# Layer 1: vector 10 of the conditioning is weighed on VectorE instead of summed on TensorE, with two weight slabs in other ring places

## The chip, the cores and the metric

The kernel runs on one core of a Trainium2 chip. Its time is the device time of one execution, in microseconds (us). The median of three runs is given, and one more execution was taken with the hardware profiler. All times below are in us unless marked otherwise, counted from the start of the profiled span.

## The reference

Two layers work on 256 tokens of width 1024. In each layer a mixer (attention and, in layer 0, convolution) and a mixture of experts (MoE) are applied one after the other, each to a normalised and modulated input:

```
c_act = silu(c)
for layer in range(2):
    mod = c_act @ w_ada[layer] + b_ada[layer]            # six vectors of 1024
    sh1, sc1, g1, sh2, sc2, g2 = split(mod, 6)
    h = rmsnorm(x, mix_norm_g[layer]) * (1 + sc1) + sh1
    y = even_mixer(h) if layer == 0 else odd_mixer(h)
    x = x + g1 * y
    h = rmsnorm(x, ffn_norm_g[layer]) * (1 + sc2) + sh2
    x = x + g2 * hierarchical_moe(h)                      # 32 experts, 2 per token
```

The twelve condition vectors (six a layer) are numbered 0 to 11. Layer 1 has vector 6 (sh1), 7 (sc1), 8 (g1), 9 (sh2), 10 (sc2) and 11 (g2). Each is the product of the one row `c_act` (1024) with a 1024x1024 slab of `w_ada`. The odd mixer of layer 1 projects h to q, k and v, has eight heads of differential attention (two score matrices a head, softmax of each, their difference times v, a norm over the head), and an output projection. All weights of all 32 experts are read in both layers: the kernel gathers each expert's tokens into 32 slots.

## The kernel before

All weights go through one ring in SBUF (`RINGT`) with four places of 32 KB a partition, 4 MB each. SyncE issues the loads one after the other from one queue, in the order in which they are written in the program. Each load has a wait ahead of it: for the semaphore that says that the last occupant of its place has been read. A load that waits holds up all that stand behind it. `head_slabs` and `mid_slabs` list the fixed slabs ahead of the experts of layer 0 and of layer 1, with their ring place and the semaphore that frees it; an expert slab is two units of 2 MB.

Ahead of the experts of layer 1 come, in this order: the projection weights of q (`odd_in` 0, place 1), k (`odd_in` 1, place 2) and v (`odd_in` 2, place 0), then vector 8 (place 3), vector 9 (place 1, when q is projected), the output projection (`odd_out`, place 3, when vector 8 has been weighed), vector 10 (place 2, when k is projected) and vector 11 (place 0, when v is projected). `load_experts(1)` issues vector 11 between the first expert units: two in place 1 as soon as vector 9 is weighed, two in place 2 as soon as vector 10 is summed, then vector 11, one unit beside the ring (`EXTRA`) after the last scores, one in place 3 after half of the output projection, one after all of it, and two in place 0 after the two halves of vector 11's sums (semaphores `ada_half` and `ada_summed`). From there on the expert units follow as the experts before them are computed, up to the end of the kernel.

There are two ways in which a condition vector is computed. `modulation_sums(n)` does it on TensorE: 32 matmuls with `c_act` as a narrow stationary operand (64 records in the trace). `weigh(n, lo, hi)` does it on VectorE: eight instructions, one for each eighth of the slab, that multiply 128x1024 weights with a column of `c_act` and add them to `ROWS`; then `add_rows(n)` sums `ROWS` over the partitions on TensorE with a few matmuls against ones. There is one `ROWS`, so `weigh(9)` waits for `add_rows(8)`. The lists `WEIGHTED` and `ADA_ORDER` say which vector goes which way: before, 8 and 9 are weighed and 10 is summed on TensorE. `take_modulation(n)` on VectorE then makes the shift or scale columns out of the sums.

Each engine works through its own written order. On TensorE, in layer 1's mixer: 16 projections of q and k (u = 0 to 15) with the head sums of their norms and `add_rows(8)` ahead of u = 14; then `project_values(0)`, `project_values(1)` in two halves (FORE and AFT) with `scores(0)` and `scores(1)` between, `add_rows(9)`, half of `project_values(2)`; then for each head h: the three transposes of its probabilities (line 2163), the mean for the norm of head h-1, `scores(h+2)`, filler work (value projections in heads 0 to 2, `modulation_sums(10)` in head 3, parts of the output projection from head 3 on), and the product with v. On VectorE: the q and k tiles (line 1488), with the weighing of vector 8 in u = 8 to 11 and the start of vector 9's in u = 14 and 15, the rest of vector 9's, `biased(0)` and `biased(1)` (scores plus bias and their maximum, line 1509), `take_modulation(9)`, and for each head h: the division and difference that make the probabilities (lines 1528 to 1538), `biased(h+2)`, `head_out(h-1)` (line 1518), and in head 3 `take_modulation(10)`. The transposes of head h wait for the difference of head h (`diff_ready`). ScalarE does the exponentials and copies out of PSUM; GpSimd builds one bias table a head (line 677).

After the heads come the rest of the output projection, the router's logits, the sums of vector 11, and the experts (lines of `quad`, whose matmuls carry line 1553, as nearly all do: the helper `mm`).

Of the kernel before, what the change touches and what calls it, by code (L numbers as in the profile page):

```python
# [36 lines left out]
def build_trunk(nc, x, c, w_ada, b_ada, mix_norm_g, ffn_norm_g, even_w_in, conv_b_glu, conv_dw, conv_dw_b,  # L37
# [33 lines left out]
    with ctx:  # L71
# [142 lines left out]
        rows_summed = sem("rows_summed")  # L214
# [4 lines left out]
        ada_ready = sem("ada_ready")  # L219
# [96 lines left out]

        ADA_ORDER = (0, 1, 2, 6, 3, 7, 4, 5, 10, 11)
        WEIGHTED = (8, 9)
        ADA_BANK = (4, 5, 4, 5, 5, 3, 5, 4, 7, 4, 6, 5)
# [11 lines left out]
        def ada(n, at):  # L331
            if n in WEIGHTED:
# [6 lines left out]
        mid_slabs = [("odd_in", 0, 1, proj_done, 26), ("odd_in", 1, 2, proj_done, 34), ("odd_in", 2, 0, proj_done, 38),  # L339
                     ada(8, 3), ada(9, 1), ("odd_out", 0, 3, wout_done, 8), ada(10, 2), ada(11, 0)]  # L340
        TURNS = [(1, 2, 0, 3), (1, 2, 0, 3)]
# [103 lines left out]
        def _(sp):  # L445
# [50 lines left out]
            def load_experts(L):  # L496
# [6 lines left out]

                for k in range(2):
                    if L == 0:
                        sp.wait_ge(*head_slabs[occupant(MOE0[0] + k)][3:])
                    else:
                        sp.wait_ge(*mid_slabs[occupant(MOE0[1] + k) - MID0][3:])
                    load_first(k, 1)
                    load_first(k + 1, 0)  # L510
# [22 lines left out]
                else:  # L533
                    sp.wait_ge(out_half, 2)
                    load_first(3, 1)
                    sp.wait_ge(wout_done, 8)
                    load_first(4, 0)
                    sp.wait_ge(ada_half, 2)
# [454 lines left out]
        def _(dve):  # L993
# [17 lines left out]
            def take_modulation(n):  # L1011
                L, j = divmod(n, 6)
                st = 2 * L + j // 3
                if j % 3 < 2:

                    if n in COPIED:
                        dve.wait_ge(ada_copied, copies_by(n))
                        sums, picked = PART[:, PART_SLOT[n], :], PART[:, 0, :].rearrange("p (k q) -> p k q", k=KD)
                    else:
                        if n == 9:  # L1020
                            dve.wait_ge(rows_summed, 2)
                        else:
                            dve.wait_ge(ada_summed, sums_by(n))
                        sums, picked = PS[:, ADA_BANK[n], 0:256], PICK
# [439 lines left out]
            def weigh(n, lo, hi):  # L1464

                s = slab_index("ada", n)
                for k in range(lo, hi):
                    if k == 0:
                        dve.wait_ge(slab_in[SPOT[s]], landed(s, 0))
                        if n == 9:  # L1470
                            dve.wait_ge(rows_summed, 1)
                        ins = v.tensor_scalar(ROWS, wide(s)[:, k, :], CCOL[:, 1, k:k + 1], None, ALU.mult)
# [41 lines left out]
            def head_out(h):  # L1514
                dve.wait_ge(o_rstd, h + 1)
                if h == 0:
                    dve.wait_ge(first_tile_read, 1)
                v.scalar_tensor_tensor(out=HT[:, h, :], in0=PS[:, 3, 0:S], scalar=CV2[:, 23:24], in1=RSo[0][:, :],
                                       op0=ALU.mult, op1=ALU.mult).then_inc(o_out, 1)

            biased(0)
            biased(1)
            take_modulation(9)
            for h in range(NH):
# [17 lines left out]
                if h:  # L1542
                    head_out(h - 1)
                if h == 3:
                    take_modulation(10)
# [5 lines left out]
        def _(pe):  # L1551
# [16 lines left out]
            def modulation_sums(n, lo=0, hi=KD):  # L1568

                s = slab_index("ada", n)  # L1570
                if lo == 0:
                    slab_ready(s)
                    if n == 10:
                        pe.wait_ge(cond_in_place, 2)
                    if n in (3, 5):
                        pe.wait_ge(ada_copied, copies_by({3: 6, 5: 7}[n]))
                    elif n > 1:
                        pe.wait_ge(ada_ready, {2: 1, 6: 2, 7: 3, 4: 4, 10: 10, 11: 11}[n])
                cond = CREP if n in ADA_HEAD else CREP1
# [560 lines left out]
            head_sums(15)  # L2140
            project_values(0, AFT)
            project_values(1, FORE)
            scores(0)
            project_values(1, AFT)
            scores(1)
            pe.wait_ge(qk_rstd, 16)
            add_rows(9)
            project_values(2, FORE)
# [9 lines left out]
            for h in range(NH):  # L2158
# [14 lines left out]
                if h == 2:  # L2173
                    project_values(3, AFT)
                if h == 3:
                    pe.wait_ge(v_out, 4)
                    modulation_sums(10)
                if h in early:
# [52 lines left out]
```

## Time and profile before

| | |
|---|---|
| median of three runs | 1240.05 us (1239.18 to 1240.52) |
| profiled execution | 1239.45 us, its span 1237.7 us |
| TensorE matmuls | 897.7 us busy, 73% of the span |
| VectorE | 336.3 us, 27% |
| ScalarE | 165.3 us, 13% |
| GpSimd | 23.7 us, 2% |
| transfers | 490.06 MB, mean 396 GB/s |
| mean granted clock of TensorE | 0.874 of full speed |

The profile is of one execution. A busy time is the sum over the instructions of an engine; matmuls are pipelined, so the end of a row can lie a little behind the start of the next. In a timeline row the first number is the start, the second the length of one instruction or of a merged run of equal ones (x and their count); a matmul in f32 is recorded more than once. In brackets stands how long the engine had been idle just before, and whose work released it. The granted clock is a share of full speed: 1.00 is 2.4 GHz, 0.50 is 1.2 GHz. The transfer share is the mean busy share of the 16 transfer engines; 1 means that they never rest.

### The profile page before, as it was taken

Reading aid. Unit: us, or ns where it says so; the run is one execution under the profiler, and the core shown is the slowest. Engines: PE = TensorE matmul, PEld = TensorE weight load, DVE = VectorE, ACT = ScalarE, POOL = GpSimd, SP = SyncE. Lnnn points to the kernel's source line nnn. Section 1 sums busy time; section 2 is a strip of 40 time slices with the busy share of each in tenths; the row PEclk is TensorE's granted clock in tenths of the full one; section 3 lists DMA queues with packets and bytes.
Section 4 is the critical chain, followed back from the end, with each engine's and each line's share of the span. In section 5 each row is a group of like instructions: output and inputs, shape, how many; then the busy total and the mean of one; then the engine's idle time right before and its main releaser. Section 6 shows DMA issues by size and latency. Waiting matters only on the chain.

```text
span 1237.7 us, 14514 instructions
## 1 busy us (share of the span) xinstructions
PE 897.7 (73%) x6018; PEld 438.2 (35%) x6018; DVE 336.3 (27%) x871; ACT 165.3 (13%) x394; POOL 23.7 (2%) x70
## 2 busy tenths in 40 slices
PE   6999999566484746556799999967465566665747
PEld 5767553121221312121278555533121222121312
DVE  2297344121211111111133653521111111212111
ACT  1103431000000000000043253400000000000000
POOL 1001100000000000000000100000000000000000
PEclk9999999787777978787999999989787877888779
DMA  9999989999999999999995837899999999999996
GB/s 341 371 410 409 411 343 421 427 428 428 426 430 428 427 430 426 430 426 429 409 409 221 318 138 316 363 425 427 429 428 427 427 429 427 429 427 429 427 423 266
DMA packets 63339, 490.06 MB, mean 396 GB/s; under 512 B 7842, under 2 KB 8243, under 8 KB 40755
## 3 DMA queue, kind: packets, MB, share of 16 engines
q1 hardware_dynamic: 59584, 486.59, 94.7%
q10 hardware_dynamic: 3698, 2.66, 0.7%
q8 instruction: 42, 0.69, 0.2%
q14 instruction: 15, 0.11, 0.0%
HBM read 488.19 MB, written 1.05 MB: 395 GB/s over the span
## 4 chain that ended last, share of the span: by engine, by line
DMA 51%; PE 38%; SPq 5%; DVE 3%; ACT 1%; issue 1%; POOL 0%; DVEq 0%
PE psum L1553 38%; DMA weight_ring<-in_moe_w_down 18%; DMA weight_ring<-in_moe_w_gate 18%; DMA weight_ring<-in_moe_w_up 14%; SPq L483 2%; DMA weight_ring<-in_w_ada 1%; SPq L584 1%; SPq L492 1%; SPq L475 1%; PE psum L1644 1%; DVE h_or_mix_T L1085 0%; DMA x_tokens<-in_x 0%; SPq L583 0%; DVE phase_region L1055 0%; DVE ada_partials L1477 0%
## 5 line engine op out<-in xcount | busy, mean ns | idle before, releaser
L1553 PE MATMUL psum<-weight_ring,h_or_mix_T 128*32 128x512 f32 (+1 forms) x2240 | 382.4, 708 | 228.4 <-DMA weight_ring<-in_moe_w_gate 140.0
L1553 PEld LDWEIGHTS psum<-weight_ring,h_or_mix_T 128*32 128x32 f32 (+1 forms) x2240 | 119.4, 135 | 473.5 <-issue 471.7
L1553 PE MATMUL psum<-weight_ring,ada_partials 128*32 128x512 f32 x1024 | 141.0, 709 | 81.6 <-DMA weight_ring<-in_moe_w_down 76.5
L1553 PE MATMUL psum<-phase_region 128*128 128x128 f32 (+5 forms) x816 | 153.9, 351 | 3.8 <-DVE x_tokens L1317 1.3
L1553 PEld LDWEIGHTS psum<-phase_region 128*128 128x128 f32 (+2 forms) x816 | 98.2, 188 | 76.4 <-issue 55.4
L1553 PE MATMUL psum<-h_or_mix_T,weight_ring 128*128 128x256 f32 (+1 forms) x528 | 115.0, 374 | 2.8 <-DVE h_or_mix_T L1085 2.7
L1553 PEld LDWEIGHTS psum<-h_or_mix_T,weight_ring 128*128 128x128 f32 x528 | 97.3, 190 | 17.5 <-issue 3.1
L1553 PEld LDWEIGHTS psum<-weight_ring,ada_partials 128*32 128x32 f32 x1024 | 39.2, 127 | 171.2 <-issue 162.3
L1381 DVE TENSOR_TENSOR phase_region<-psum,gate_rows 128x512 f32<-128x512 f32 x32 | 22.1, 692 | 232.9 <-PE psum L1553 232.9
L1368 DVE SCALAR_TENSOR_TENSOR phase_region<-phase_region,psum 128x512 f32<-128x512 f32 x16 | 11.0, 686 | 236.1 <-ACT phase_region L899 236.1
L1373 DVE SCALAR_TENSOR_TENSOR ada_partials<-phase_region,psum 128x512 f32<-128x512 f32 x16 | 16.8, 1050 | 205.8 <-PE psum L1553 205.8
L899 ACT ACTIVATE phase_region<-psum 128x512 f32<-128x512 f32 x16 | 9.6, 597 | 460.5 <-PE psum L1553 460.5
L885 ACT ACTIVATE h_or_mix_T<-psum,shift,scale 128x128 f32<-128x128 f32 x56 | 21.1, 456 | 297.4 <-PE psum L1553 297.4
L1317 DVE TENSOR_TENSOR x_tokens<-psum,x_tokens 128x512 f32<-128x512 f32 x72 | 49.3, 690 | 23.7 <-PE psum L1553 23.7
L1145 DVE SCALAR_TENSOR_TENSOR phase_region<-phase_region,conv_taps 128x256 f32<-128x256 f32 x120 | 48.1, 477 | 0.0
L1553 PE MATMUL psum<-weight_ring,phase_region 128*32 128x256 f32 (+1 forms) x640 | 31.1, 348 | 2.1 <-DMA weight_ring<-in_w_ada 2.1
L1553 PEld LDWEIGHTS psum<-weight_ring,phase_region 128*32 128x32 f32 x640 | 19.4, 114 | 13.1 <-DMA weight_ring<-in_w_ada 3.6
L1307 DVE TENSOR_SCALAR h_or_mix_T<-psum,scale,shift 128x128 f32<-128x128 f32 x56 | 19.1, 403 | 10.2 <-PE psum L1553 9.9
L1488 DVE SCALAR_TENSOR_TENSOR phase_region<-psum,small_cols,phase_region 128x256 f32<-128x256 f32 x16 | 7.7, 484 | 48.0 <-ACT phase_region L963 48.0
L1477 DVE SCALAR_TENSOR_TENSOR ada_partials<-weight_ring,cond_cols,ada_partials 128x1024 f32<-128x1024 f32 x14 | 18.2, 1299 | 0.4
L677 POOL TENSOR_SCALAR phase_region<-neg_distance 128x384 f32<-128x384 f32 x8 | 6.0, 752 | 553.4 <-DVE phase_region L1488 522.1
L940 ACT ACTIVATE phase_region<-phase_region,expert_onehot 128x128 f32<-128x128 f32 (+1 forms) x32 | 14.1, 443 | 8.7 <-DVE expert_onehot L1512 8.7
(211 smaller groups left out, 478.2 us busy)
## 6 DMA issues: line engine op xcount, KB each, us to landing
weight_ring<-in_moe_w_up SPq DMA_DIRECT2D x64, 2048.0 KB, 20.1
weight_ring<-in_moe_w_down SPq DMA_DIRECT2D x64, 2048.0 KB, 19.8
weight_ring<-in_moe_w_gate SPq DMA_DIRECT2D x62, 2048.0 KB, 20.1
weight_ring<-in_w_ada SPq DMA_DIRECT2D x10, 3072.0 KB, 20.3
weight_ring<-in_odd_w_in SPq DMA_DIRECT2D x6, 2048.0 KB, 24.9
weight_ring<-in_w_ada SPq DMA_DIRECT2D x10, 1024.0 KB, 22.3
weight_ring<-in_w_ada SPq DMA_DIRECT2D x4, 2048.0 KB, 17.1
weight_ring<-in_even_w_in SPq DMA_DIRECT2D x3, 2048.0 KB, 22.2
```

The source lines that it names most:

```text
L475: sp.dma_start(dst, src).then_inc((slab_in, rest_in)[half][SPOT[n]], 16)
L483: sp.dma_start(region(n, half).rearrange("p (e n) -> p e n", e=1), src[L, :, bass.ds(quad * WIDE + (k % 2 * 2 + half), 1), :]).then_inc(fi ...
L492: sp.dma_start(by_quarter(EXTRA if first else region(n, half)), src[L, :, quad * WIDE:(quad + 1) * WIDE, at:at + QUARTER]).then_inc(extra_ ...
L885: a.activation(XT[:, buf, k, :], PS[:, 2 + k // 4, (k % 4) * P:(k % 4 + 1) * P], ACT.Identity, scale=SCALE[:, stage, k:k + 1], bias=SHIFT[ ...
L940: ins = a.activation(v, v, ACT.Exp, bias=STo[:, h % 2, 4 + k:5 + k], accum_out=STo[:, h % 2, 8 + k:9 + k])
L1145: ins = v.scalar_tensor_tensor(out=CACC[:, b, :], in0=src, scalar=tap, in1=CACC[:, b, :], op0=ALU.mult, op1=ALU.add)
L1307: v.tensor_scalar(XT[:, buf, k, :], PS[:, 2 + k // 4, (k % 4) * P:(k % 4 + 1) * P], SCALE[:, stage, k:k + 1], SHIFT[:, stage, k:k + 1], AL ...
L1317: v.tensor_tensor(xs, PS[:, 4 + t, :], xs, ALU.add).then_inc(x_added, 1)
L1373: v.scalar_tensor_tensor(out=HID[:, :, :].rearrange("p k q -> p q k"), in0=TH[:, :].rearrange("p (q k) -> p q k", k=KF), scalar=0.5, in1=P ...
L1381: v.tensor_tensor(YS[:, h * HALF:(h + 1) * HALF], PS[:, 6 + h, :], GATE[:, 1, h * HALF:(h + 1) * HALF], ALU.mult).then_inc(y_ready, 1)
L1477: ins = v.scalar_tensor_tensor(out=ROWS, in0=wide(s)[:, k, :], scalar=CCOL[:, 1, k:k + 1], in1=ROWS, op0=ALU.mult, op1=ALU.add)
L1553: return pe.matmul(out_, lhsT, rhs, start=first, stop=last, **kw)
```

## The change

Vector 10 goes from `ADA_ORDER` to `WEIGHTED`. Its slab takes ring place 3 when vector 8 has been weighed; the output projection's slab takes place 2 when k is projected. VectorE weighs vector 10 in pieces: two instructions ahead of `biased(0)`, one ahead of `biased(1)`, two at the end of head 0, two at the end of head 1, one at the end of head 2. As there is one `ROWS`, the first of them waits for `add_rows(9)`, and `add_rows(9)` moves on TensorE from behind `scores(1)` to behind `project_values(0, AFT)`. `modulation_sums(10)` leaves head 3; `add_rows(10)` stands in head 4, and `take_modulation(10)` moves from head 3 to head 4. The expert units that went to place 2 after vector 10's sums and those that went to place 3 after the output projection swap their times of issue.

```diff
--- before.py
+++ after.py
@@ -314,8 +314,8 @@
 
         fills = {0: 3, 1: 4}
 
-        ADA_ORDER = (0, 1, 2, 6, 3, 7, 4, 5, 10, 11)
-        WEIGHTED = (8, 9)
+        ADA_ORDER = (0, 1, 2, 6, 3, 7, 4, 5, 11)
+        WEIGHTED = (8, 9, 10)
         ADA_BANK = (4, 5, 4, 5, 5, 3, 5, 4, 7, 4, 6, 5)
         JOIN_BANK = {2: 4, 5: 4, 8: 7, 11: 5}
         COPIED = (2, 6, 7, 5, 11)
@@ -337,7 +337,7 @@
                       ("even_in", 2, 0, proj_done, 18), ada(2, 1), ada(6, 2), ada(3, 3),
                       ada(7, 1), ada(4, 2), ("even_out", 0, 0, wout_done, 4), ada(5, 3)]
         mid_slabs = [("odd_in", 0, 1, proj_done, 26), ("odd_in", 1, 2, proj_done, 34), ("odd_in", 2, 0, proj_done, 38),
-                     ada(8, 3), ada(9, 1), ("odd_out", 0, 3, wout_done, 8), ada(10, 2), ada(11, 0)]
+                     ada(8, 3), ada(9, 1), ada(10, 3), ("odd_out", 0, 2, wout_done, 8), ada(11, 0)]
         TURNS = [(1, 2, 0, 3), (1, 2, 0, 3)]
         ATTN = NPAIR * P
         EVEN_COLS = (slice(3 * ATTN, 3 * ATTN + 2 * CONV), slice(2 * ATTN, 3 * ATTN), slice(0, 2 * ATTN))
@@ -501,7 +501,7 @@
                     else:
                         load_unit(L, k, half, 0)
 
-                for k in range(2):
+                for k in ((0, 1), (0, 3))[L]:
                     if L == 0:
                         sp.wait_ge(*head_slabs[occupant(MOE0[0] + k)][3:])
                     else:
@@ -531,10 +531,9 @@
                     sp.wait_ge(ada_summed, sums_by(5))
                     load_first(4, 0)
                 else:
-                    sp.wait_ge(out_half, 2)
-                    load_first(3, 1)
-                    sp.wait_ge(wout_done, 8)
-                    load_first(4, 0)
+                    for k in range(1, 3):
+                        sp.wait_ge(*((out_half, 2), (wout_done, 8))[k - 1])
+                        load_first(k, 2 - k)
                     sp.wait_ge(ada_half, 2)
                     load_first(2, 1)
                     sp.wait_ge(ada_summed, sums_by(11))
@@ -1017,8 +1016,8 @@
                         dve.wait_ge(ada_copied, copies_by(n))
                         sums, picked = PART[:, PART_SLOT[n], :], PART[:, 0, :].rearrange("p (k q) -> p k q", k=KD)
                     else:
-                        if n == 9:
-                            dve.wait_ge(rows_summed, 2)
+                        if n in WEIGHTED:
+                            dve.wait_ge(rows_summed, n - 7)
                         else:
                             dve.wait_ge(ada_summed, sums_by(n))
                         sums, picked = PS[:, ADA_BANK[n], 0:256], PICK
@@ -1467,8 +1466,8 @@
                 for k in range(lo, hi):
                     if k == 0:
                         dve.wait_ge(slab_in[SPOT[s]], landed(s, 0))
-                        if n == 9:
-                            dve.wait_ge(rows_summed, 1)
+                        if n > 8:
+                            dve.wait_ge(rows_summed, n - 8)
                         ins = v.tensor_scalar(ROWS, wide(s)[:, k, :], CCOL[:, 1, k:k + 1], None, ALU.mult)
                     else:
                         if k == ADA_FIRST:
@@ -1518,7 +1517,9 @@
                 v.scalar_tensor_tensor(out=HT[:, h, :], in0=PS[:, 3, 0:S], scalar=CV2[:, 23:24], in1=RSo[0][:, :],
                                        op0=ALU.mult, op1=ALU.mult).then_inc(o_out, 1)
 
+            weigh(10, 0, 2)
             biased(0)
+            weigh(10, 2, 3)
             biased(1)
             take_modulation(9)
             for h in range(NH):
@@ -1541,7 +1542,9 @@
                     biased(h + 2)
                 if h:
                     head_out(h - 1)
-                if h == 3:
+                if h < 3:
+                    weigh(10, (3, 5, 7)[h], (5, 7, 8)[h])
+                if h == 4:
                     take_modulation(10)
             head_out(NH - 1)
             moe(1)
@@ -1570,12 +1573,12 @@
                 s = slab_index("ada", n)
                 if lo == 0:
                     slab_ready(s)
-                    if n == 10:
+                    if n == 11:
                         pe.wait_ge(cond_in_place, 2)
                     if n in (3, 5):
                         pe.wait_ge(ada_copied, copies_by({3: 6, 5: 7}[n]))
                     elif n > 1:
-                        pe.wait_ge(ada_ready, {2: 1, 6: 2, 7: 3, 4: 4, 10: 10, 11: 11}[n])
+                        pe.wait_ge(ada_ready, {2: 1, 6: 2, 7: 3, 4: 4, 11: 11}[n])
                 cond = CREP if n in ADA_HEAD else CREP1
                 for k in range(lo, hi):
                     if k == ADA_FIRST:
@@ -2139,12 +2142,12 @@
             project_values(0, FORE)
             head_sums(15)
             project_values(0, AFT)
+            pe.wait_ge(qk_rstd, 16)
+            add_rows(9)
             project_values(1, FORE)
             scores(0)
             project_values(1, AFT)
             scores(1)
-            pe.wait_ge(qk_rstd, 16)
-            add_rows(9)
             project_values(2, FORE)
 
             def head_mean(h):
@@ -2172,9 +2175,8 @@
                     project_values(3, FORE)
                 if h == 2:
                     project_values(3, AFT)
-                if h == 3:
-                    pe.wait_ge(v_out, 4)
-                    modulation_sums(10)
+                if h == 4:
+                    add_rows(10)
                 if h in early:
                     for u, blocks in enumerate(early[h]):
                         if blocks:
```

## Rows read from the trace of the kernel before

**Rows 1.** Windows: engines' busy us (instructions), TensorE's granted clock, transfer share, GB/s.
```profile
720.00:732.00 12.00, 11.72 (x49) 6.30 (x48) 6.54 (x32) 7.32 (x25) 1.02 (x2) 1.00 0.00 1
...
790.00:808.00 18.00, 18.00 (x156) 7.04 (x156) 5.94 (x18) 3.50 (x6) 0.00 (x0) 1.00 1.02 431
```

**Rows 2.** Timeline of SyncE's issue queue, 600 to 840: start, length, line, transfer.
```profile
683.05 0.37 SPq L457 DMA_DIRECT2D weight_ring<-in_odd_w_out  x1
...
706.37 31.21 SPq L492 DMA_DIRECT2D weight_ring<-in_moe_w_gate  x3
...
784.69 2.06 SPq L483 DMA_DIRECT2D weight_ring<-in_moe_w_up  x2
```

**Rows 3.** Timeline of VectorE, 680 to 710: start, length; idle before, releaser.
```profile
680.43 2.60 DVE L1477 SCALAR_TENSOR_TENSOR ada_partials<-weight_ring,cond_cols,ada_partials 128x1024 f32<-128x1024 f32 x2
...
698.16 8.19 DVE L1477 SCALAR_TENSOR_TENSOR ada_partials<-weight_ring,cond_cols,ada_partials 128x1024 f32<-128x1024 f32 x6
...
709.02 0.29 DVE L1509 CUSTOM_DVE_ANT_0 phase_region<-psum,phase_region 128x128 f32<-128x128 f32 x1 [1.36 <-PE psum L1553]
```

**Rows 4.** Timeline of TensorE, 683 to 714, the queue around `add_rows(9)`.
```profile
683.17 1.96 PE L1553 MATMUL psum<-ada_partials,ones 128*128 128x512 f32 x4 [0.25 <-DVE ada_partials L1477]
...
696.60 7.03 PE L1553 MATMUL psum<-weight_ring,h_or_mix_T 128*128 128x512 f32 x16
703.56 0.93 PE L1553 MATMUL psum<-phase_region 64*128 64x128 f32 x8
...
708.05 0.93 PE L1553 MATMUL psum<-phase_region 64*128 64x128 f32 x8
708.90 0.64 PE L1553 MATMUL psum<-ada_partials,ones 128*32 128x256 f32 x8
...
713.23 0.55 PE L2163 MATMUL psum<-ident,phase_region 128*128 128x128 f32 x3
```

**Rows 5.** Timeline of TensorE, heads 1 to 5: transposes, and vector 10's sums.
```profile
718.75 0.49 PE L2163 MATMUL psum<-ident,phase_region 128*128 128x128 f32 x3
...
725.07 0.49 PE L2163 MATMUL psum<-ident,phase_region 128*128 128x128 f32 x3
...
731.38 0.49 PE L2163 MATMUL psum<-ident,phase_region 128*128 128x128 f32 x3
...
733.50 3.66 PE L1553 MATMUL psum<-weight_ring,neg_tri_and_one 128*32 128x256 f32 x64
...
741.28 0.49 PE L2163 MATMUL psum<-ident,phase_region 128*128 128x128 f32 x3
...
746.95 0.55 PE L2163 MATMUL psum<-ident,phase_region 128*128 128x128 f32 x3 [0.64 <-DVE phase_region L1538]
```

**Rows 6.** Timeline of VectorE, heads 0 to 5.
```profile
714.68 0.29 DVE L1509 CUSTOM_DVE_ANT_0 phase_region<-psum,phase_region 128x128 f32<-128x128 f32 x1 [1.51 <-PE psum L1553]
...
717.18 0.75 DVE L1538 SCALAR_TENSOR_TENSOR phase_region<-phase_region,expert_onehot 128x128 f32<-128x128 f32 x2
...
737.23 0.60 DVE L1025 TENSOR_TENSOR phase_region<-psum,own_column 128x256 f32<-128x256 f32 x1 [1.82 <-PE psum L1553]
...
738.60 0.17 DVE L1528 RECIPROCAL expert_onehot<-expert_onehot 128x4 f32<-128x4 f32 x1
...
743.52 0.29 DVE L1509 CUSTOM_DVE_ANT_0 phase_region<-psum,phase_region 128x128 f32<-128x128 f32 x1 [3.25 <-PE psum L1553]
...
748.83 0.29 DVE L1509 CUSTOM_DVE_ANT_0 phase_region<-psum,phase_region 128x128 f32<-128x128 f32 x1 [1.94 <-PE psum L1553]
```

**Rows 7.** Timeline of TensorE, expert stages: groups of 64 after idle time.
```profile
340.50 10.02 PE L1553 MATMUL psum<-weight_ring,h_or_mix_T 128*32 128x512 f32 x64 [10.01 <-DMA weight_ring<-in_moe_w_gate]
...
817.33 7.07 PE L1553 MATMUL psum<-weight_ring,ada_partials 128*32 128x512 f32 x64 [1.74 <-ACT phase_region L903]
...
1087.97 8.35 PE L1553 MATMUL psum<-weight_ring,h_or_mix_T 128*32 128x512 f32 x64 [5.97 <-DMA weight_ring<-in_moe_w_up]
```

**Rows 8.** Windows of 1 us: granted clock as work resumes at 852.30.
```profile
852.00:853.00 1.00, 0.70 (x4) 0.23 (x8) 0.00 (x0) 0.00 (x0) 0.00 (x0) 0.50 1.00 426
```

## The prediction

> **What bounds the kernel now.** I read the page's slices first: transfers run at full rate nearly everywhere but for a hole in the attention of layer 1. The windows view gives the hole and what follows: no transfers between 720 and 732, and from 790 on a full stream again [rows 1]. So the end is set by when that last stream can start, and nothing before it is short of bandwidth. The issue queue says what starts it: each load waits for a place in the ring, and the last place before the stream comes with the sums of condition vector 11, at 784.69 [rows 2]. Everything issued before that finds idle transfer time. The chain of waits shows what 784.69 hangs on: for the attention of layer 1 it names almost only TensorE, with short VectorE and ScalarE links between heads. A microsecond lost on that chain between 696 and 784 is therefore a microsecond at the end; a load that comes earlier in the hole gains nothing by itself.
>
> **The change part by part.** I call T(h) the start of the transposes of head h on TensorE. Before, T(0) to T(5) are 713.23, 718.75, 725.07, 731.38, 741.28 and 746.95 [rows 4, 5].
>
> *The early sum of vector 9.* `add_rows(9)` waits until VectorE has weighed all of vector 9, which ends at 698.16 + 8.19 = 706.35 [rows 3]. Before, TensorE came to it only after `scores(1)`, at 708.90, and did not wait [rows 4]. Now it stands behind `project_values(0, AFT)`, whose end is 696.60 + 7.03/2 = 700.1 (the row holds it and `project_values(1, FORE)`, equal halves). TensorE takes its queue in order, so `project_values(1)`, `scores(0)` and `scores(1)` all stand behind this wait, and VectorE's `biased(0)` and `biased(1)` wait for those. VectorE cannot be sooner: its 8 weighings run back to back. `add_rows(8)` shows the hand-over: VectorE ends at 680.43 + 2.60 = 683.03, TensorE starts at 683.17 [rows 3, 4], 0.14. So: start 706.49; the sum 0.6 (its row: 0.64, overlapping the next); `project_values(1, FORE)` 3.5; `scores(0)` and `project_values(1, AFT)` 708.05 − 703.56 = 4.5. `scores(1)` starts at 706.49 + 0.6 + 3.5 + 4.5 = 715.1 instead of 708.05: **+7.0**. From there to T(0) the chain is the old one: `biased(1)` waits for TensorE [rows 3], then vector 9 is taken and head 0 divided. The first three weighings of vector 10 (about 3.4 together) lie beside this wait: VectorE would otherwise wait for `scores(0)` and `scores(1)`. If TensorE did not stall, they would cost up to those 3.4.
>
> *The clock after the stall.* TensorE idles 6.4 there. The trace has 39 groups of 64 matmuls in the expert stages that came after an idle time of 5.4 to 11.1; all were slower than the 7.07 of the group after 1.74 idle: 8.35 to 10.02, mean 9.2 [rows 7]; the granted clock was 0.50, that is 1.2 GHz, at their start [rows 8]. Price: 1.3 to 2.95; I take the mean, **+2.2**, as the matmuls behind the stall are dense and fill more than that time. If the clock holds it is 0; below nothing it can't be.
>
> The Trainium skill, "TensorE: Matmul & The Clock Gate", section "What's actually happening", says it as a rule that speaks against this change: the slow clock is the default, and only activity releases it. The rows agree, 39 times of 39. By the rule alone the stall costs its length and then half speed; by the rows the second part is the 2.2 already in the sum.
>
> *The weighings between heads.* A weighing takes 8.19/6 = 1.37 in the row of six [rows 3], beside GpSimd's bias tables; alone 2.60/2 = 1.30. I take 1.37. They stand between `head_out(h-1)` and the division of head h+1, for which TensorE waits with T(h+1). Is VectorE ahead far enough? T(4) to T(5) was such a VectorE-bound step: 5.67, TensorE idle 0.64 before T(5) [rows 5]. From T(4) to the first bias of the next scores were 743.52 − 741.28 = 2.24, from T(5) 748.83 − 746.95 = 1.88 [rows 5, 6]; the 0.36 between is a wait for ScalarE that is gone when TensorE comes late. So VectorE's own loop is 5.67 − 0.36 = 5.31, TensorE's 725.07 − 718.75 − 0.36 = 5.96. Slack 0.65, weighings 2.73:
> T(0) to T(1): before, VectorE's division ended at 717.18 + 0.75 = 717.93 [rows 6], 4.70 after T(0); now 4.70 + 0.05 + 2.73 = 7.48 instead of 5.52, +1.96.
> T(1) to T(2): 5.31 + 2.73 = 8.04 instead of 6.32, +1.72.
> T(2) to T(3), one weighing: 6.68 instead of 6.31, +0.37.
> Together **+4.05**. From below: hidden by TensorE, 0; from above: added whole, 5 × 1.37 = 6.9.
>
> The Trainium skill, "SBUF — State Buffer", section "Who interferes with whom", says that a VectorE instruction with two SBUF inputs and a GpSimd one that reads SBUF block each other whole. Each weighing pair now meets one bias table. The before shows the pair at 1.37 instead of 1.30, so an estimate from that is 0.1 to 0.2 a head, already in the 1.37; blocking for a whole bias table in each of three heads would add about another microsecond.
>
> *Vector 10's sums leave TensorE.* `modulation_sums(10)`, 64 recorded matmuls of 3.66 in head 3 [rows 5], goes; T(3) to T(4) falls from 9.90 to TensorE's 5.96: **−3.95**. What is late next there is TensorE itself.
>
> *Taking vector 10 in head 4.* Four small matmuls (0.6) lie in TensorE's idle time. On VectorE `take_modulation(10)`, 738.60 − 737.23 = 1.37 [rows 6], moves from beside the 3.66 in head 3 to head 4, which was VectorE-bound: **+1.37**. Hidden it would be 0.1, as TensorE idled 0.64 and gets 0.6 more work.
>
> *The swapped slabs.* Vector 10's slab is issued at the old out-projection's turn, 683.05 [rows 2], and finds idle transfers; it is wanted from 707. The out-projection is issued some 10 later, wanted in head 3. Ring place 3 comes free with the last weighing, about 2 before T(3), at 741 to 743; the old place 2 came free in time for the issue that ends at 706.37 + 31.21 = 737.6 [rows 2]. The later loads (8 MB, about 20 at the rate of rows 1) still end long before the experts. The first gate and up quarters that now wait for the output projection are 2 MB each in an empty stream; I cost all this at 0, covered by the idle time of the transfers. Without that cover it would be 3 to 5.
>
> Sum: 7.0 + 2.2 + 4.05 − 3.95 + 1.37 = **+10.7**. On the profiled execution (1239.45, span 1237.7) that is 1250.15; the median of the runs is 0.6 above it, so about **1250.8**. After T(5) nothing of the change is left on the chain, so I expect the shift unchanged at 784.69.
>
> **The rivals.**
> *The clock holds.* Against: 39 of 39. For: those idle times followed sparser work, here dense projections precede. 8.5, so 1248.5.
> *The weighings hide behind TensorE's filler*, as TensorE was busy in all but 0.6 of heads 1 to 4: then 4.05 falls away and 10.7 becomes 6.7, 1246.7. Against: the slack of 0.65 against 2.73.
> *Faster.* Place: `add_rows(9)`. If TensorE reaches it after 706.35, nothing stalls, and with VectorE's idle time taking the weighings the change is worth the 3.66 of `modulation_sums(10)`: 1236.4. It decides at the point where the projections before it end later than the weighings, 6.4 later than the rows say. For: before, it came 2.5 after them. Against: the new place in the queue.
> *Worse:* collisions with the bias tables, or loads that come too late for the first quarters; 3 more, 1254.
>
> **How the numbers follow.** Forecast 0.63 (own range 1249 to 1252.5); the clock holds 0.12; hidden weighings 0.10; faster 0.06; worse 0.09. The range 1246 to 1253 leaves out the faster case, most of the worse one and little else. About 0.2% (2.5) is what a measurement of this kernel can tell from no change. Faster 0.06; within it 0.04, for a hidden weighing together with a shorter stall; slower 0.90.
>
> **What would show it.** TensorE idle about 6.4 before the 128x256 matmuls of `add_rows(9)`, released by VectorE, and a granted clock of 0.50 behind it; `scores(1)` about 9 later; TensorE idle of 1.5 to 2 before T(1) and T(2), released by VectorE; T(3) to T(4) near 6; the issue now at 784.69 at about 795. The prediction is wrong if TensorE doesn't stall there, if T(5) is less than 7 late, or if the last issue is shifted by clearly less than T(5).

## The result, and the profile after

The changed kernel takes 1251.74 (median of 4 runs, 1248.36 to 1253.59) against 1239.62 (median of 4) for the kernel before: ratio 1.0100, 95% interval 1.0088 to 1.0112. It is slower by 12.1; 1250.8 was forecast, within 1246 to 1253.

The profiled execution is the fastest of the four (1248.36, span 1246.4), so its times are read from a mark inside it. Up to SyncE's issue of vector 9's slab the two programs run the same work; that issue is at 659.21 before and at 658.23 after. I call this the zero of a profile, and every shift below is a time from the zero, less the same before. This is the timeline of TensorE after, in layer 1's attention, the counterpart of [rows 4, 5]:

```profile
695.62 3.60 PE L1556 MATMUL psum<-weight_ring,h_or_mix_T 128*128 128x512 f32 x8
705.50 1.08 PE L1556 MATMUL psum<-ada_partials,ones 128*32 128x256 f32 x8 [6.29 <-DVE ada_partials L1476]
706.51 5.75 PE L1556 MATMUL psum<-weight_ring,h_or_mix_T 128*128 128x512 f32 x8
712.20 0.93 PE L1556 MATMUL psum<-phase_region 64*128 64x128 f32 x8
...
716.68 0.93 PE L1556 MATMUL psum<-phase_region 64*128 64x128 f32 x8
...
721.87 0.55 PE L2166 MATMUL psum<-ident,phase_region 128*128 128x128 f32 x3 [0.63 <-DVE phase_region L1539]
...
728.99 0.55 PE L2166 MATMUL psum<-ident,phase_region 128*128 128x128 f32 x3 [1.44 <-DVE phase_region L1539]
...
736.97 0.55 PE L2166 MATMUL psum<-ident,phase_region 128*128 128x128 f32 x3 [1.86 <-DVE phase_region L1539]
...
737.88 1.58 PE L1556 MATMUL psum<-phase_region 64*128 64x128 f32 x8
739.39 4.68 PE L1556 MATMUL psum<-weight_ring,h_or_mix_T 128*128 128x512 f32 x8
...
744.56 0.49 PE L2166 MATMUL psum<-ident,phase_region 128*128 128x128 f32 x3
...
750.87 0.49 PE L2166 MATMUL psum<-ident,phase_region 128*128 128x128 f32 x3
...
757.91 0.55 PE L2166 MATMUL psum<-ident,phase_region 128*128 128x128 f32 x3 [1.71 <-DVE phase_region L1539]
...
793.65 3.66 PE L1556 MATMUL psum<-weight_ring,neg_tri_and_one 128*32 128x256 f32 x64
```

TensorE ends `project_values(0, AFT)` at 699.2 and starts the sum of vector 9 at 705.50, after 6.29 of idle time whose releaser is VectorE's weighing (`ada_partials`). The next projection takes 5.75 where its twin took 3.60. The idle times before the transposes at 728.99, 736.97 and 757.91 (1.44, 1.86, 1.71) are released by line 1539, the division of the head: VectorE is late there. The 3.66 of vector 10's sums is gone from head 3. The last row, vector 11's sums, gives the ring its last place. Counted from the zeros it is 11.93 late against the same row in TensorE's timeline before:

```profile
782.70 3.66 PE L1553 MATMUL psum<-weight_ring,neg_tri_and_one 128*32 128x256 f32 x64
```

The windows of 1 us after show the granted clock (third column from the end), as [rows 8] do before:

```profile
703.00:704.00 1.00, 0.00 (x0) 0.00 (x0) 1.00 (x1) 0.00 (x0) 0.00 (x0) 0.93 1.01 406
704.00:705.00 1.00, 0.00 (x0) 0.00 (x0) 0.96 (x2) 0.00 (x0) 0.00 (x0) 0.50 0.79 315
...
706.00:707.00 1.00, 1.00 (x9) 0.49 (x2) 0.28 (x1) 0.00 (x0) 0.00 (x0) 0.50 0.43 66
...
710.00:711.00 1.00, 1.00 (x3) 0.51 (x2) 0.00 (x0) 0.00 (x0) 0.00 (x0) 0.66 1.00 410
...
738.00:739.00 1.00, 1.00 (x8) 0.74 (x8) 0.00 (x0) 0.88 (x3) 0.00 (x0) 0.50 0.03 8
```

TensorE did nothing from 699.2 to 705.50; the granted clock fell to half (1.2 GHz) late in the microsecond from 703 and rose again in the microsecond from 710. It fell once more, at 738, with TensorE busy, and was back in the microsecond from 741: that is why `scores(4)` takes 1.58 and the projection behind it 4.68 instead of 0.93 and 3.70.

This is the timeline of VectorE after, the counterpart of [rows 3, 6]:

```profile
697.17 8.18 DVE L1476 SCALAR_TENSOR_TENSOR ada_partials<-weight_ring,cond_cols,ada_partials 128x1024 f32<-128x1024 f32 x6
706.72 0.75 DVE L1471 TENSOR_SCALAR ada_partials<-weight_ring,cond_cols 128x1024 f32<-128x1024 f32 x1 [1.36 <-PE psum L1556]
...
713.17 0.29 DVE L1508 CUSTOM_DVE_ANT_0 phase_region<-psum,phase_region 128x128 f32<-128x128 f32 x1 [4.38 <-PE psum L1556]
...
724.63 2.72 DVE L1476 SCALAR_TENSOR_TENSOR ada_partials<-weight_ring,cond_cols,ada_partials 128x1024 f32<-128x1024 f32 x2
...
732.59 2.74 DVE L1476 SCALAR_TENSOR_TENSOR ada_partials<-weight_ring,cond_cols,ada_partials 128x1024 f32<-128x1024 f32 x2
```

The weighings of vector 9 end at 705.35, 0.15 ahead of the sum. The first weighings of vector 10 come right behind the sum, beside TensorE's slow projection, and VectorE still idles 4.38 behind them until `scores(0)`. The pairs in heads 0 and 1 take 2.72 and 2.74, where a pair alone took 2.60 [rows 3]. In GpSimd's timeline the bias table that starts beside the pair of head 0, at 724.80, takes 1.47 (line 676); without weighings between heads (e2, below) the same table takes 0.51. So in head 0 it is mostly GpSimd that is held up.

This is the issue queue after, the counterpart of [rows 2], and in a second block the same queue before. The first row of each block is the zero, the last the output store:

```profile
658.23 0.37 SPq L457 DMA_DIRECT2D weight_ring<-in_w_ada  x1
...
682.07 0.37 SPq L457 DMA_DIRECT2D weight_ring<-in_w_ada  x1
...
742.60 0.34 SPq L483 DMA_DIRECT2D weight_ring<-in_moe_w_up  x1
...
804.04 6.21 SPq L483 DMA_DIRECT2D weight_ring<-in_moe_w_down  x3
...
835.41 1.97 SPq L483 DMA_DIRECT2D weight_ring<-in_moe_w_up  x4
...
1241.13 3.16 SPq L601 DMA_DIRECT2D out<-x_tokens  x4
```

```profile
659.21 0.37 SPq L457 DMA_DIRECT2D weight_ring<-in_w_ada  x1
...
793.08 6.21 SPq L483 DMA_DIRECT2D weight_ring<-in_moe_w_down  x3
...
824.46 2.06 SPq L483 DMA_DIRECT2D weight_ring<-in_moe_w_up  x4
...
1230.77 3.16 SPq L602 DMA_DIRECT2D out<-x_tokens  x4
```

Place 3 comes free at 742.6. The issues at 804.04 and 835.41 are 11.94 and 11.93 late, counted from the zeros, so the shift of vector 11's sums goes whole into the last stream. Behind that this one execution ends sooner: from the issue of the store to the end of the span it takes 5.3 instead of 6.9, and the stream 0.6 less, so its end, counted from the zeros, is only 9.7 late (its span is 8.7 longer). The next profile doesn't repeat that: there (e0) the sums are 11.65 late and the end 11.16.

### The profile page after: what moved, and what is told of

It reads as the page before. It is cut to its first block, busy times and chain, and to the rows that moved or that the text cites. A ratio compares the mean times of both kernels' runs of the same rounds, so it can differ in the third digit from the quotient of the medians.

```text
span 1246.4 us, 14410 instructions
## 1 busy us (share of the span) xinstructions
PE 897.5 (72%) x5962; PEld 437.0 (35%) x5962; DVE 345.7 (28%) x879; ACT 165.1 (13%) x394; POOL 25.6 (2%) x70
## 4 chain that ended last, share of the span: by engine, by line
DMA 51%; PE 38%; DVE 4%; SPq 4%; ACT 1%; issue 1%; POOL 0%; DVEq 0%
PE psum L1556 38%; DMA weight_ring<-in_moe_w_down 18%; DMA weight_ring<-in_moe_w_gate 18%; DMA weight_ring<-in_moe_w_up 14%; SPq L483 2%; DMA weight_ring<-in_w_ada 2%; DVE ada_partials L1476 1%; SPq L492 1%; SPq L475 1%; SPq L473 0%; DVE phase_region L1508 0%; DVE phase_region L1539 0%; PE psum L1647 0%; PE psum L2166 0%; DVE h_or_mix_T L1084 0%
## 5 line engine op out<-in xcount | busy, mean ns | idle before, releaser
L1476 DVE SCALAR_TENSOR_TENSOR ada_partials<-weight_ring,cond_cols,ada_partials 128x1024 f32<-128x1024 f32 x21 | 27.4, 1306 | 0.6
```

Source lines behind the costliest of these rows:

```text
L1476: ins = v.scalar_tensor_tensor(out=ROWS, in0=wide(s)[:, k, :], scalar=CCOL[:, 1, k:k + 1], in1=ROWS, op0=ALU.mult, op1=ALU.add)
```

## The experiments

All edits are to the changed kernel, unless said otherwise. The table gives, from one profile each, the shifts of T(0) to T(5), of vector 11's sums and of the end of the span, all counted from the zeros, and the median of the runs with its ratio to the kernel before on the same chip.

```
                          T(0)  T(1)  T(2)  T(3)  T(4)  T(5)  sums11  end     median   ratio (95%)
changed kernel           +9.62 +11.22 +12.88 +14.16 +10.57 +11.94 +11.93  +9.68  1251.74  1.0100 (1.0088-1.0112)
e0 the same again        +9.04 +10.64 +12.30 +12.58  +8.64 +10.01 +11.65 +11.16  1250.31  1.0090 (1.0077-1.0104)
e1 no stall              -0.01  +1.07  +2.66  +4.26  +2.27  +3.29  +3.28  +3.34  1242.43  1.0027 (1.0015-1.0039)
e8 e1 again              +0.01  +1.09  +2.68  +4.29  +2.30  +3.32  +3.32  +3.26  1242.70  1.0017 (1.0008-1.0026)
e9 e1, idle filled       +0.01  +1.09  +2.68  +4.29  +2.31  +3.32  +3.32  +3.55  1244.24  1.0035 (1.0022-1.0049)
e2 no head weighings     +9.86  +9.86  +9.86  +9.86  +6.27  +7.63  +7.62  +7.37  1246.72  1.0064 (1.0050-1.0077)
e3 stall filled          +7.04  +8.64 +10.30 +11.58  +8.00  +9.37  +9.36  +9.64  1249.61  1.0086 (1.0072-1.0100)
e6 stall, heads filled   +7.03  +8.63 +10.30 +10.58  +6.63  +8.00  +9.64 +10.00  1248.11  1.0067 (1.0053-1.0081)
e7 the stall alone       +9.33  +9.33  +9.33  +9.33  +9.33  +9.33  +9.32  +9.41  1249.44  1.0078 (1.0064-1.0091)
e5 the slabs alone        0.00   0.00  -0.01  -0.01   0.00   0.00  -0.01  +0.27  1240.50  1.0006 (0.9997-1.0015)
e4 earlier weighings     +0.29  +0.29  +0.92  +0.57  -2.28  -2.46  -2.46  -2.71  1236.21  0.9975 (0.9965-0.9986)
```

**e0, the yardstick.**

> The changed kernel again, unaltered, as the yardstick for the three that follow. Theory (TensorE stalls 6.4 at the early sum of vector 9, the granted clock falls behind it, and the five weighings between heads delay the transposes): 1250 to 1253, a stall of 6.3 and a granted clock of 0.50 behind it again, and a second fall of the clock near head 2 as in the first profile (738 to 741). Rival (the weighings alone make the loss): the same time; this run doesn't tell them apart.

The median is 1250.31. The stall (6.29) and the fall of the clock behind it are there again. The second fall is too, but in head 5. This is the timeline of TensorE there:

```profile
706.13 1.08 PE L1556 MATMUL psum<-ada_partials,ones 128*32 128x256 f32 x8 [6.29 <-DVE ada_partials L1476]
...
756.60 0.55 PE L2166 MATMUL psum<-ident,phase_region 128*128 128x128 f32 x3 [1.72 <-DVE phase_region L1539]
...
757.51 1.31 PE L1556 MATMUL psum<-phase_region 64*128 64x128 f32 x8
758.75 4.97 PE L1556 MATMUL psum<-weight_ring,h_or_mix_T 128*128 128x512 f32 x8
```

**e7, the stall alone.** One part of the change in the kernel before:

```diff
             project_values(0, AFT)
+            pe.wait_ge(qk_rstd, 16)
+            add_rows(9)
             project_values(1, FORE)
...
             scores(1)
-            pe.wait_ge(qk_rstd, 16)
-            add_rows(9)
```

> The kernel before with one part of the change alone: the sum of vector 9's rows moves from behind scores(1) to behind project_values(0, AFT). Vector 10 stays on TensorE, the slabs stay. Theory: TensorE idles 6.3 there, the granted clock falls, T(0) is 9.0 to 9.9 late and stays so to the end: 1248.5 to 1249.5. Rival (the weighings make the loss): 1239.5 to 1241.

The median is 1249.44. Every T is 9.33 late, and the end 9.41: nothing of the stall is taken back. TensorE's timeline shows the wait and, far behind it, the old head 3:

```profile
707.27 1.08 PE L1553 MATMUL psum<-ada_partials,ones 128*32 128x256 f32 x8 [6.29 <-DVE ada_partials L1477]
...
723.35 0.55 PE L2163 MATMUL psum<-ident,phase_region 128*128 128x128 f32 x3 [0.63 <-DVE phase_region L1538]
...
743.62 3.66 PE L1553 MATMUL psum<-weight_ring,neg_tri_and_one 128*32 128x256 f32 x64
```

**e1, the stall undone**, with all eight weighings between heads:

```diff
             project_values(0, AFT)
-            pe.wait_ge(qk_rstd, 16)
-            add_rows(9)
             project_values(1, FORE)
...
             scores(1)
+            pe.wait_ge(qk_rstd, 16)
+            add_rows(9)
...
-            weigh(10, 0, 2)
             biased(0)
-            weigh(10, 2, 3)
             biased(1)
...
-                if h < 3:
-                    weigh(10, (3, 5, 7)[h], (5, 7, 8)[h])
+                if h < 4:
+                    weigh(10, 2 * h, 2 * h + 2)
```

> The early sum of vector 9 goes back behind scores(1), and vector 10 is weighed two instructions a head at the end of heads 0 to 3. All eight weighings now lie between heads, so the stall is undone and the weighings are more. Theory: no idle TensorE before the sum, T(0) as in the kernel before (0 instead of +9.6); heads 0 to 3 at 7.5, 8.0, 8.0, 8.0 instead of 5.5, 6.3, 6.3, 9.9, and +1.4 in head 4, together +4.9: 1244.5, or 1246 if the clock falls in the heads. Rival (the weighings alone make the loss, the stall is hidden): not below the changed kernel, 1252 or more.

The median is 1242.43, 7.9 under e0 with more weighings between heads, so the rival that the weighings alone make the loss is out. T(0) is back where it was. The heads cost 3.3, less than the 4.9 expected: head 0 takes 6.6 instead of 7.5 (the first instruction of its pair takes 0.75), the loops of heads 1 to 3 came to 7.91 instead of 8.04, and head 4 costs 1.0 instead of 1.4.

```profile
708.26 0.64 PE L1554 MATMUL psum<-ada_partials,ones 128*32 128x256 f32 x8
...
712.58 0.55 PE L2164 MATMUL psum<-ident,phase_region 128*128 128x128 f32 x3
...
719.18 0.55 PE L2164 MATMUL psum<-ident,phase_region 128*128 128x128 f32 x3 [0.92 <-DVE phase_region L1537]
...
727.09 0.55 PE L2164 MATMUL psum<-ident,phase_region 128*128 128x128 f32 x3 [1.79 <-DVE phase_region L1537]
```

There is no idle time before the sum at 708.26, and TensorE waits 0.92 and 1.79 for VectorE before the transposes.

**e2, no weighings between heads.** Vector 10 is summed over three of its eight parts here; the wait for the second half of its slab moves to the third.

```diff
-                    if k < KD - 1:
+                    if k < (KD if n < 10 else 3) - 1:
...
-                if h < 3:
-                    weigh(10, (3, 5, 7)[h], (5, 7, 8)[h])
```

> The five weighings of vector 10 between heads are left out (that vector is then summed over three of its eight parts); the early sum and its stall stay. Theory: T(0) late by 9.6 as in the changed kernel, then heads 0 to 2 at TensorE's own pace (5.5, 6.3, 6.3), no second fall of the clock, -3.95 in head 3 and +1.4 in head 4: +7.0, 1246.7. Rival (TensorE's filler hides the weighings): the same as the changed kernel, 1251 to 1252. Rival (the weighings alone make the loss): near the kernel before or faster, 1236 to 1240.

The median is 1246.72, as expected to a tenth. T(0) to T(3) keep one shift, 9.86; the clock doesn't fall a second time; head 3 gives 3.59 back and head 4 takes 1.36. With the five weighings go 3.6 of the median (1250.31 − 1246.72); in that lies a second fall as e0's profile has it and this one hasn't. On the chain heads 0 to 2 add nothing here and 3.54 in e0: the weighings are not hidden.

**e3, the stall filled.**

```diff
             pe.wait_ge(qk_rstd, 16)
+            keep_warm(5, 22)
             add_rows(9)
```

> 22 idle matmuls of 128x128 on the identity (some 5.5 by the 2.27 that nine of them take at the end of the kernel) fill the stall ahead of the early sum of vector 9; all else as in the changed kernel. Theory: the sum starts when it did, the granted clock stays at 1.00 behind it, scores(1) comes 2.2 sooner: 1249.5 (1248.5 to 1250.5). If the second fall near head 2 also goes, 1.6 less again. Rival (the clock behind the stall costs nothing at the end): the same as the changed kernel, 1251 to 1252.

The median is 1249.61, where the theory put it, but chain and median differ here. The timeline shows the fill, and the sum on time behind it:

```profile
700.48 5.07 PE L1556 MATMUL psum<-ident 128*128 128x128 f32 x44
706.85 0.64 PE L1556 MATMUL psum<-ada_partials,ones 128*32 128x256 f32 x8 [1.29 <-DVE ada_partials L1476]
...
720.73 0.55 PE L2167 MATMUL psum<-ident,phase_region 128*128 128x128 f32 x3 [0.63 <-DVE phase_region L1539]
...
736.74 1.64 PE L1556 MATMUL psum<-phase_region 64*128 64x128 f32 x8
```

The granted clock stayed at 1.00 to 736, and T(0) is 7.04 late instead of 9.04 to 9.86: the clock's price on the chain is 2.0 to 2.8. The second fall came in head 2 (`scores(4)` 1.64). The sums of vector 11 are 2.3 sooner than in e0. The median is only 0.7 lower, with intervals that overlap: the times alone don't show this price.

**e6, the heads filled too.**

```diff
                    skip_group_check=True).then_inc(o_done, 1)
+                if h < 2:
+                    keep_warm(5, 5)
```

> The changed kernel with the stall filled by 22 idle matmuls and, in heads 0 and 1, five more each (1.3) in the idle time ahead of the next transposes. Theory (the second fall of the clock comes of that idle time): no granted clock under 1.00 between 700 and 757; T(5) some 1.7 sooner than with the stall filled alone; 1248 (1247 to 1249). Rival (the second fall has another cause): it is still there, 1249.6 as before.

The median is 1248.11, where the theory put it, but the profile doesn't bear out its reason: head 2 is free of the fall, and the clock fell in head 5 instead (`scores(7)` takes 1.40 behind an idle time of 1.71), so that vector 11's sums come no sooner than in e3. This profile is of the slowest of the five runs (1252.7), with the latest zero of all (662.31). Up to T(5) it has no fall, and T(5) is 8.00 late, 1.37 sooner than in e3 where 1.7 was expected: 8.00 is what the change costs at full clock.

**e5, the slabs alone**, on the kernel before: the slabs' places and the order of the first expert loads as in the change, vector 10 on TensorE.

```diff
-                     ada(8, 3), ada(9, 1), ("odd_out", 0, 3, wout_done, 8), ada(10, 2), ada(11, 0)]
+                     ada(8, 3), ada(9, 1), ada(10, 3), ("odd_out", 0, 2, wout_done, 8), ada(11, 0)]
...
```

> The kernel before with the slabs of vector 10 and of the output projection swapped and the order of the first expert loads that follows from it; vector 10 is still summed on TensorE. Theory (the loads lie in the idle time of the transfers): 1239.4, no change beyond 0.2%. Rival (the gate and up quarters that now wait for the output projection come late): 3 to 5 longer, 1242 to 1244, with TensorE waiting for a transfer in the first expert group.

The median is 1240.50 against 1239.73: ratio 1.0006, interval 0.9997 to 1.0015. The shifts are within 0.01 of nothing up to vector 11's sums. The swap costs the chain nothing, and the 3 to 5 of the rival are out: the interval leaves at most 1.9.

**e8 and e9, the spread of e1.** The seven runs of e1 lie between 1240.63 and 1244.31. e8 is e1 unaltered; e9 fills the idle time ahead of the transposes of heads 1 to 4:

```diff
                    skip_group_check=True).then_inc(o_done, 1)
+                if h == 3:
+                    pe.wait_ge(v_out, 4)
+                if h < 4:
+                    keep_warm(5 if h < 3 else 6, (3, 6, 6, 6)[h])
```

> The kernel without the stall, unaltered, once more, as the yardstick for the next and to see whether its runs spread again over 1240.6 to 1244.3. Theory (in some executions the clock falls in the heads, behind the short idle times that the weighings leave): the same spread, and a profile either without a fall (chain 3.3 later than in the kernel before) or with one (4.5 to 5.5 later).

> The same kernel with the idle time ahead of the transposes of heads 1 to 4 filled by 3, 6, 6 and 6 idle matmuls. Theory: the fills lie inside the idle time and cost nothing, the clock has less cause to fall: all runs near the lower end, median 1241 to 1241.5, and no fall in the profile unless behind head 4, which is not filled. Rival (the spread has another cause, such as the transfers): the same spread and median as the kernel without fills.

The medians are 1242.70 and 1244.24. The filled kernel isn't faster, its chain is the same to 0.01, and neither profile has a fall. The theory that falls in the heads make this spread has failed. A part of the spread lies before all this: the zero itself, with the same work ahead of it, is between 658.14 (e2) and 662.31 (e6) in the twelve profiles. Between the profiles of e1 and e8, one and the same program, the zero moves by 1.48 (658.57 and 660.05) and the span by 1.4 (1240.4 and 1241.8): nothing of that difference lies in the heads. What makes it so stays open, and so does e9's 1.5.

**e4, the same aim without the stall.**

```diff
-                if 8 <= u < 12:
-                    weigh(8, 2 * (u - 8), 2 * (u - 7))
-                if u == 13:
+                if 5 <= u < 9:
+                    weigh(8, 2 * (u - 5), 2 * (u - 4))
+                if u == 10:
                     take_modulation(8)
-                if u > 13:
-                    weigh(9, 2 * (u - 14), 2 * (u - 13))
-            weigh(9, 4, KD)
+                if 10 <= u < 15:
+                    weigh(9, max(0, 2 * (u - 11) + 1), min(KD, 2 * (u - 10) + 1))
...
-            weigh(10, 0, 2)
+            weigh(10, 0, 5)
             biased(0)
-            weigh(10, 2, 3)
+            weigh(10, 5, 7)
             biased(1)
...
-                if h < 3:
-                    weigh(10, (3, 5, 7)[h], (5, 7, 8)[h])
-                if h == 4:
+                if h == 1:
+                    weigh(10, 7, KD)
+                if h == 3:
                     take_modulation(10)
```

On TensorE `add_rows(8)` stands ahead of u = 12, `add_rows(9)` ahead of `project_values(0, AFT)`, and `add_rows(10)` in head 3, behind a wait for the fourth value tile.

> The same aim without the stall: vector 8 is weighed in u = 5 to 8 instead of 8 to 11, its sum stands ahead of u = 12, vector 9 is weighed in u = 10 to 14, its sum stands ahead of project_values(0, AFT), and vector 10 is weighed five instructions ahead of biased(0), two ahead of biased(1), one in head 1; its sum and take_modulation(10) stand in head 3. Theory: VectorE is ahead at both sums, so TensorE doesn't stall; T(0) +0.6, head 1 +0.4, head 3 -3.95 + 0.7: T(5) 2.3 sooner than in the kernel before, 1237.2. Rival (weighing on VectorE costs what it saves even so): 1239 to 1241.

The median is 1236.21: faster than the kernel before, ratio 0.9975 (0.9965 to 0.9986). The chain is 2.46 shorter, 2.3 was expected.

```profile
674.30 1.88 PE L1554 MATMUL psum<-ada_partials,ones 128*128 128x512 f32 x4
...
695.51 0.64 PE L1554 MATMUL psum<-ada_partials,ones 128*32 128x256 f32 x8
...
712.83 0.55 PE L2164 MATMUL psum<-ident,phase_region 128*128 128x128 f32 x3 [0.64 <-DVE phase_region L1537]
...
733.38 0.64 PE L1554 MATMUL psum<-ada_partials,ones 128*32 128x256 f32 x8
...
743.80 0.55 PE L2164 MATMUL psum<-ident,phase_region 128*128 128x128 f32 x3 [0.64 <-DVE phase_region L1537]
```

None of the three sums waits for VectorE (no idle time in their rows), and the waits left before a head are at most 0.64.

## Why the prediction was right, step by step

*What bounds the kernel* was right. e7 puts 9.33 on TensorE's chain and finds 9.32 at vector 11's sums and 9.41 at the end.

*The early sum of vector 9, +7.0,* was right. With the clock held, T(0) is 7.04 (e3) and 7.03 (e6) late.

*The clock after the stall, +2.2:* the mechanism was right. T(0) late by 9.04, 9.33, 9.62 and 9.86 (e0, e7, the changed kernel, e2), less 7.04, is 2.00, 2.29, 2.58 and 2.82, mean 2.4. It lies within the bounds of 1.3 to 2.95; the rows' own mean, 9.2 less 7.07, is 2.13 rather than 2.2. What sets the price between the bounds can be read from the windows in which the clock rises again (e0, e7 and e2; the changed kernel's stands above):

```profile
710.00:711.00 1.00, 1.00 (x4) 0.52 (x3) 0.00 (x0) 0.00 (x0) 0.00 (x0) 0.93 1.03 422
...
711.00:712.00 1.00, 1.00 (x3) 0.48 (x2) 0.00 (x0) 0.00 (x0) 0.00 (x0) 0.57 0.99 397
...
711.00:712.00 1.00, 1.00 (x4) 0.35 (x2) 0.00 (x0) 0.00 (x0) 0.00 (x0) 0.96 1.02 418
```

A mean of 0.93 in a microsecond that starts at 0.50 and ends at 1.00 puts the rise at 710.14 in e0. TensorE is at work again from 706.13 in e0, 707.27 in e7, 705.50 in the changed kernel and 705.42 in e2, so by this estimate it worked at half clock for 4.01, 4.59, 5.18 and 5.66. Half of each is 2.00, 2.30, 2.59 and 2.83, which are the four prices to 0.01: the price is half of the time that TensorE, resumed, works at half clock. All four agree with the rule of the Trainium skill that only activity releases the slow clock ("TensorE: Matmul & The Clock Gate", "What's actually happening"): the clock is at 0.50 when TensorE starts again, and rises with TensorE at work.

*The weighings between heads, +4.05,* were right in kind, 0.5 too dear. At full clock heads 0, 1 and 2 take 1.60, 1.66 and 0.28 more (e0), together 3.54. Most of the error, 0.36, is in head 0: in its old division, from which I started, the first instruction of line 1529 took 0.51 beside a bias table (0.23 in the heads behind it), and I added another meeting with the 1.37. The pairs of 2.72 and 2.74 bear out the 1.37. By the Trainium skill, "SBUF — State Buffer", "Who interferes with whom", such a VectorE instruction and a GpSimd one that reads SBUF block each other whole. In head 0 the trace shows that on GpSimd's side: its table grew from 0.51 to 1.47, and the chain doesn't pass through GpSimd. VectorE lost 0.12 to 0.14 a pair, not a whole table in each head.

*Vector 10's sums, −3.95, and its taking, +1.37:* −3.94 (e0) and +1.37. Where the clock had just been low in head 2 (the changed kernel) T(3) comes without VectorE being late, and head 3 gives back 3.59.

*The slabs, 0,* were right (e5).

*What the sum lacked* is the second fall of the clock. I costed the idle time in the heads by its length alone. At full clock the terms come to 8.0 (T(5) in e6); with the mean price of the fall behind the stall, 10.4; the chain shows 11.65 (e0) and 11.93 (the changed kernel). The rest is the second fall: 1.35 between T(2) and T(4) in the changed kernel, 1.64 behind T(5) in e0. So "unchanged" behind T(5) failed in e0, where the shift grows from 10.01 to 11.65. That the forecast of 10.7 came so near is in part luck, as the heads' 0.5 too much made up for a third of what was left out. That the second fall comes from the idle time in the heads is not shown: 17 idle times of 1.7 to 1.9 stand before transposes in the eight profiles that have them, and the clock fell right behind four of them; e1 and e8 have eight of them and no fall. What sets it off stays open.

*The rivals:* "the clock holds" and "the weighings hide" are refuted by e0 against e3 and by e2. "Worse" isn't seen: the pairs lose 0.14 at most, and the slabs cost nothing. "Faster" had the right point of decision: e4 lets VectorE be done before TensorE arrives, and is faster, though its chain gains 2.46 and not the 3.66.

## What to carry to other kernels

A sum that moves forward in an in-order queue takes its wait with it: compare when its input is ready with when the queue now reaches it, and count all that stands behind. Work moved to an idle engine is free only where that engine is ahead by more than the work's length; here VectorE idled nearly 3 in a head (it was busy 6.54 of the 12 of [rows 1]), but was ahead of TensorE by only 0.65, as estimated from [rows 5, 6]. Moving the producers earlier (e4) rather than the consumer turned a loss of 1% into a gain of 0.25%.

## What the runs showed of the hardware that was not expected

In four profiles TensorE's clock fell to half with the engine busy, 1.0 to 1.4 after the end of an idle time of only 1.7 to 1.9 (at 738.0 in the changed kernel, 757.9 in e0, 736.9 in e3, 759.3 in e6), and came back between 3 and 4 later; behind thirteen other such idle times it didn't fall. Where no fall comes in, two profiles of one program agree to some hundredths on the chain of layer 1's attention (e1 and e8: T(0) to T(5) within 0.03), while the moment at which that chain starts moves by 4 between the twelve profiles. With falls, two profiles of the changed kernel differ by 0.6 at T(0) and by 1.9 at T(5). A stall's price on the clock was half of the time that TensorE then worked at 0.50, to 0.01 in four profiles. A GpSimd table that started beside a weighing took 1.47 instead of 0.51, while the pair of weighings took 2.72 instead of 2.60.
